# Moving two of the second gate's weight pieces ahead of the expert stream

## The chip, the cores and the metric

The kernel runs on the 8 cores of one Trainium2 chip. Each core computes its own block of 128 tokens of the output; the cores exchange nothing. The time is that of the slowest core, in microseconds on the device. It is the median of the runs of one kernel on one chip.

## The reference

One decoder block over 1024 tokens of width 1024, in float32. Two sub-layers, each modulated by a conditioning vector `c` through shift, scale and gate:

```python
mod = jax.nn.silu(c) @ w_ada[l] + b_ada[l]
shift1, scale1, gate1, shift2, scale2, gate2 = [m[:, None, :] for m in jnp.split(mod, 6, axis=-1)]
h = x * (1.0 + scale1) + shift1
...                                   # windowed attention and pooling -> mix
x = layer_norm(DEEPNORM_ALPHA * x + (1.0 + gate1) * mix, ln1_g[l], ln1_b[l])
h2 = x * (1.0 + scale2) + shift2
y = peer_ffn(h2, w_pq[l], peer_k1[l], peer_k2[l], peer_u[l], peer_v[l])
x = layer_norm(DEEPNORM_ALPHA * x + (1.0 + gate2) * y, ln2_g[l], ln2_b[l])
```

`peer_ffn` scores each token's query against two sets of 128 keys for 8 heads, takes the best 16 of the sums per head, and so picks 128 of 16384 experts per token. For each pick it forms `gelu(h2 . u)` times a softmax gate, and adds that multiple of the row `v`. `gate2` enters only in the last line: the second gate is `silu(c)` times the last 1024 columns of `w_ada`, plus a bias row.

## The kernel before

A core holds its 128 tokens on the 128 partitions. The work runs in stages: modulation pieces and the token mixing (to about 115 us), the query matmuls of the 8 heads with the first routing on VectorE, then a long stream over the 128 picks, then the last norm.

The stream: for pick `k`, GpSimd issues an indirect DMA (L418) that brings each token's own expert row, `u` and `v` together, 8 KB per token, 1 MB per pick; tokens whose expert belongs to one of 16 frequently used second keys are left out of this gather, since those rows are loaded once for all tokens. VectorE forms the dot product with `u` (`hidden`, L1199), ScalarE makes gelu, weight and a diagonal matrix of it (`weights`, L521 to L539), TensorE adds the diagonal times `v` for two picks together (`add_pair`, L794) and frees the two buffers (`slot_free`). The buffers are a ring of 15 slots (`slots`, L203), which is put together from memory that earlier stages have released: parts of the input projection (`in_slot`), of the output projection (`out_slot`), of the modulation pieces (`ada_slot`) and a spare one. `slot_of` (L376) says what GpSimd waits for at the first turn of each slot; later turns wait for the slot to be freed.

The order of the stream is written out: `ring_order` lists the events, and each event has a turn in the ring. Besides the picks there are the hot rows' `u` (UP, after the picks of `UP_AFTER`), the hot rows' `v` (DOWN, from pick 103 on) and the second gate's weights (MOD, after the picks of `MOD_AFTER`). `w_ada` for the second gate is 4 MB and comes in four pieces of 1 MB. SyncE loads each into its ring slot as soon as the slot is free (L347), and TensorE multiplies it with the broadcast `silu(c)`, eight matmul records over 128x512 for each piece (`add_modulation`, L914), summing in two banks; behind the last piece it adds the bias row (L622). ScalarE copies the result into `gate` at pick `GATE_AT`, and it is used after the last pick (L1290).

Between picks 57 and 92 TensorE has one more duty: `spread` (L890), 32 batches of four tokens that turn the gates of the hot picks into a dense matrix of weights. VectorE makes the operands (`row_ones`, L1220) and takes the results (`hot_weight`, L1238). The gathers of DOWN wait for its end (`down_ready`).

Ahead of the stream SyncE issues the eight query weights `w_pq`, 1 MB each (L343). VectorE's program there is: `route(0)`, `route_keys(1)`, `share(0)`, then `hidden(0)` to `hidden(3)`, `route_picks(1)`, `hidden(4)`, `hidden(5)`, `share(1)`, which waits for ScalarE's softmax (L519), and so on.

Of the kernel before, what the change touches and what calls it, by code (L numbers as in the profile page):

```python
# [13 lines left out]
ALU = mybir.AluOpType  # L14
# [7 lines left out]
D = 1024  # L22
DC = D // P
NB = 512
# [25 lines left out]
SHIFT1, SCALE1, GATE1, SHIFT2, SCALE2, GATE2 = range(6)  # L50
KIND_ORDER = (SCALE1, SHIFT1, GATE1, SCALE2, SHIFT2, GATE2)
PIECE_J = 2
PIECES = DC // PIECE_J
# [15 lines left out]
SLOT = 2 * D  # L69
# [10 lines left out]
RING = 15  # L80
NORM_AT = 105
UP, PICK, DOWN, MOD = "up", "pick", "down", "modulation"
UP_AFTER = (7, 7, 13, 19, 23, 29, 33, 39)
DOWN_AFTER = tuple(k | 1 for k in range(103, 103 + 2 * HOT_SLOTS, 2))
MOD_AFTER = (59, 65, 71, 77)
GATE_AT = MOD_AFTER[-1] + 3
EARLY_ROUTES, SECOND_ROUTE = 2, 3
ROUTE_AFTER = dict(zip(range(EARLY_ROUTES, PEER_HEADS), (8, 16, 24, 32, 40, 48)))
# [31 lines left out]
TURN = {event: n for n, event in enumerate(ORDER)}  # L120
# [61 lines left out]
def build(nc, d):  # L182
    with ExitStack() as ctx:
        sb = lambda n, s, t=F32: ctx.enter_context(nc.sbuf_tensor(n, s, t))
        sem = lambda n: ctx.enter_context(nc.semaphore(n))
# [4 lines left out]
        spare = sb("spare", [P, SLOT])  # L190
# [9 lines left out]
        out_slot = [wout[:, n * SLOT:(n + 1) * SLOT] for n in range(4)]  # L200
        ada_slot = [wada[:, n, :, :].rearrange("p j n -> p (j n)") for n in range(PIECES)]
        wpq = [s.rearrange("p (j n) -> p j n", j=DC) for s in (*ada_slot[0:3], *in_slot)]
        slots = [ada_slot[3], early[:, 3 * SLOT:4 * SLOT], *out_slot[0:2], spare[:, :], *ada_slot[0:3], *out_slot[2:4], *in_slot]  # L203
        hot_w = early[:, 0:HOT * P].rearrange("p (c t) -> p c t", c=HOT)
        uT = early[:, HOT * P:HOT * P + 2 * D].rearrange("p (b j e) -> p b j e", b=2, j=DC)

# [27 lines left out]
        gate = sb("gate", [P, D])  # L234
# [61 lines left out]
        order_ready, h2_turn_done, h2_moved = sem("order_ready"), sem("h2_turn_done"), sem("h2_moved")  # L296
        index_turned, index_moved, index_ready = sem("index_turned"), sem("index_moved"), sem("index_ready")
        gates_turned, gates_moved = sem("gates_turned"), sem("gates_moved")
        gate2_in = [sem(f"gate2_in{n}") for n in range(PIECES)]
        slot_free, out_ready = sem("slot_free"), sem("out_ready")  # L300
        square_ready, norms_done, rank_ready, hot_keys_done, up_ready = sem("square_ready"), sem("norms_done"), sem("rank_ready"), sem("hot_keys_done"), sem("up_ready")
# [8 lines left out]
        @block.sync  # L310
        def _(sp):
            def load_kind(kind, first=0, end=PIECES):
                for n in range(first, end):
                    if kind != KIND_ORDER[0]:
                        before = KIND_ORDER[KIND_ORDER.index(kind) - 1]
                        sp.wait_ge(ada_by_dve if on_vector(before, n) else ada_by_pe, pieces_used(before, n))
                    sp.dma_start(wada[:, n, :, :], d["w_ada"][kind, n]).then_inc(ada_in[n], 16)

            sp.dma_start(c_col[:, :], d["c"]).then_inc(c_in, 16)
            load_kind(SCALE1)  # L320
            sp.dma_start(keysT[:, :, :], d["keysT"]).then_inc(keys_in, 16)
            load_kind(SHIFT1)
            sp.dma_start(b_col[:, :, :], d["b_col"]).then_inc(b_in, 16)
            sp.dma_start(hT[:, :, :], d["xT"]).then_inc(xT_in, 16)
            for n in range(PIECES):
                js = slice(n * PIECE_J, (n + 1) * PIECE_J)
                sp.dma_start(w_qkv[:, js, :], d["w_qkv"][n]).then_inc(w_qkv_in[n], 16)
            sp.dma_start(w_pin[:, :, :], d["w_pin"]).then_inc(w_pin_in, 16)
            for dst, name in ((mix_const[:, :], "mix_const"), (w_pool[:, :, :], "w_pool"), (pool_col[:, :], "pool_scale")):
                sp.dma_start(dst, d[name]).then_inc(mix_in, 16)  # L330
            sp.dma_start(sink[:, :], d["attn_sinks"].to_broadcast([P, HEADS])).then_inc(mix_in, 16)
            load_kind(GATE1)
            for n in range(2):
                js = slice(n * DC // 2, (n + 1) * DC // 2)
                sp.dma_start(w_out[:, js, :], d["w_out"][n]).then_inc(w_out_in, 16)
            load_kind(SCALE2)
            load_kind(SHIFT2)
            for h in range(PEER_HEADS):
                if h < 3:
                    sp.wait_ge(ada_by_dve, pieces_used(SHIFT2, h))  # L340
                elif h == 3:
                    sp.wait_ge(out_done, 1)
                sp.dma_start(wpq[h], d["w_pq"][h]).then_inc(wpq_in[h], 16)  # L343
            for n in range(PIECES):
                turn = TURN[MOD, n]
                sp.wait_ge(slot_free, turn - RING + 1)
                sp.dma_start(slots[turn % RING].rearrange("p (j n) -> p j n", j=PIECE_J), d["w_ada"][GATE2, n]).then_inc(gate2_in[n], 16)  # L347
            for n, cols in enumerate(OUT_PARTS):
                sp.wait_ge(out_ready, n + 1)
                sp.dma_start(d["out"][:, cols], z[:, cols]).then_inc(out_stored, 16)  # L350
            sp.wait_ge(out_stored, 16 * len(OUT_PARTS))
# [3 lines left out]
        def _(pool):  # L355
# [20 lines left out]
            def slot_of(turn):  # L376

                if turn == 0:
                    pool.wait_ge(ada_by_pe, pieces_used(SHIFT2, PIECES - 1))
                elif turn == 1:  # L380
                    pool.wait_ge(x1_ready, 1)
                elif turn in (2, 3, 8, 9):
                    pool.wait_ge(out_done, 1)
                elif turn == 4:
                    pool.wait_ge(spare_clear, 1)
                elif turn < 8:
                    pool.wait_ge(q_done, turn - 4)
                elif turn < RING:
                    pool.wait_ge(q_done, turn - 6)
                else:  # L390
                    pool.wait_ge(slot_free, turn - RING + 1)
                return turn % RING
# [225 lines left out]
        def _(pe):  # L618
# [287 lines left out]
            def add_modulation(n):  # L906

                turn = TURN[MOD, n]
                if n == 0:
                    pe.wait_ge(by_pick_taken, 1)  # L910
                pe.wait_ge(gate2_in[n], 16)
                for j in range(PIECE_J):
                    for half in range(2):
                        last = mm(bank(half), c_rep[:, n * PIECE_J + j, :], slots[turn % RING][:, j * D + half * NB:j * D + (half + 1) * NB],  # L914
                                  start=(n == 0 and j == 0), stop=False)
                last.then_inc(slot_free, 1)
                if n == PIECES - 1:
                    bias_row(0, 0, ROW[GATE2], False)
                    bias_row(0, 1, ROW[GATE2], False).then_inc(gate_done, 1)

# [59 lines left out]
        def _(dve):  # L980
            V = nc.vector
# [202 lines left out]
            def share(h):  # L1184

                dve.wait_ge(soft_done, h + 1)
                ks = slice(h * TOPK, (h + 1) * TOPK)
                chain.link(V.reciprocal(soft_sum[:, h, 1:2], soft_sum[:, h, 0:1]))
                chain.link(V.tensor_scalar(shares[:, ks], soft[:, h, :], soft_sum[:, h, 1:2], None, ALU.mult))
                V.scalar_tensor_tensor(gates[:, ks], expert_f[:, h, :], COLD, shares[:, ks], ALU.is_lt, ALU.mult).then_inc(gates_ready, 1)  # L1190
# [60 lines left out]
            route(0)  # L1251
            route_keys(1)
            share(0)
            dve.wait_ge(h2_ready, 1)
            for k in range(STEPS):
                hidden(k)
# [115 lines left out]
```

## Time and profile before

| what | us |
| --- | --- |
| three runs, median | 550.16 |
| three runs, lowest and highest | 546.25, 552.73 |
| the profiled execution | 550.78 |
| its span, slowest core (6) | 549.0 |
| spans of the other cores, least and most | 525.4, 543.8 |
| PE busy in the span | 439.0 (80%) |
| VectorE busy | 352.3 (64%) |
| ScalarE busy | 172.2 (31%) |
| GpSimd busy | 206.0 (38%) |

The DMA engines of core 6 moved 168 MB, 306 GB/s over the whole span. Busy shares are means over stages with different limits, so the profile has to be read by stretches: a stretch whose DMA share is near 1 is bound by the transfers, one where TensorE is busy throughout and DMA is below 1 is bound by TensorE. The granted clock is a share of TensorE's full speed; 1.00 is 2.4 GHz and 0.50 is 1.2 GHz, and a value between is a mean over a stretch.

### The profile page before, as it was taken

The numbers are of one execution on the slowest core, as the hardware profiler recorded it, in microseconds if no ns is written. First come the engines' busy times: TensorE is split into PE (matmuls) and PEld (weight loads), VectorE is DVE, ScalarE is ACT, GpSimd is POOL, SyncE is SP. The second block draws the span as 40 slices with busy tenths as digits, with TensorE's granted clock in tenths as the row PEclk, the third lists the DMA queues.
The fourth block names the chain that finished last, engine by engine and source line by source line (L and its number), as shares of the span: only waits on it lengthen the run. The fifth ranks groups of instructions, "written<-read, shape, count | busy, mean of one in ns | idle before, by whom it ended". The sixth has DMA issues, their size and how long they took to land.

```text
span 549.0 us, 6943 instructions; the slowest of 8 cores (525.4 to 549.0 us)
## 1 busy us (share of the span) xinstructions
PE 439.0 (80%) x2347; PEld 241.9 (44%) x2347; DVE 352.3 (64%) x1030; ACT 172.2 (31%) x515; POOL 206.0 (38%) x184
## 2 busy tenths in 40 slices
PE   2559988959867786886746578999999979998692
PEld 0346553459845444554431134564646523332230
DVE  6750868857669884958598865764626593332355
ACT  1100270001163456534442622321222263231250
POOL 6000000211637466354423452332324587786001
PEclk9999998969999999899887687656566778879797
DMA  8999999997999999999999999998776899999961
GB/s 249 340 330 336 343 342 341 335 337 232 343 320 337 334 322 319 318 348 331 341 329 316 339 337 336 342 319 267 238 234 192 264 322 315 323 332 333 325 239 38
DMA packets 30530, 167.99 MB, mean 306 GB/s; under 512 B 7802, under 2 KB 8186, under 8 KB 12975
## 3 DMA queue, kind: packets, MB, share of 16 engines
q0 software_dynamic: 23280, 121.73, 67.1%
q1 hardware_dynamic: 7056, 45.70, 24.3%
q8 instruction: 18, 0.29, 0.2%
q10 hardware_dynamic: 160, 0.13, 0.1%
q14 instruction: 16, 0.13, 0.1%
HBM read 196.31 MB, written 0.52 MB: 359 GB/s over the span
## 4 chain that ended last, share of the span: by engine, by line
PE 44%; DMA 29%; issue 10%; DVE 10%; ACT 4%; POOL 1%; POOLq 0%; SPq 0%; DVEq 0%; another core or an unknown queue 0%; ACTq 0%
PE ps L794 15%; DMA w_in_then_mix_then_wpq<-in_uv_dram,expert_u 10%; DMA w_ada_pieces<-in_w_ada_dram 8%; PE ps L890 7%; PE ps L764 6%; DMA w_in_then_mix_then_wpq<-in_uv_dram,mixed_expert_u 6%; DMA w_out_then_wpq<-in_uv_dram,mixed_expert_u 5%; PE ps L665 3%; PE ps L721 3%; PE ps L914 3%; PE ps L903 2%; DVE w_in_then_mix_then_wpq L1199 1%; PE ps L856 1%; DVE early L1012 1%; ACT diag L441 1%
## 5 line engine op out<-in xcount | busy, mean ns | idle before, releaser
L524 ACT ACTIVATE act_u<-hid 128x1 f32<-128x1 f32 x128 | 25.6, 200 | 170.1 <-DVE w_in_then_mix_then_wpq L1199 69.2
L794 PE MATMUL ps<-w_in_then_mix_then_wpq,diag 64*64 64x512 f32 x304 | 58.6, 793 | 21.2 <-ACT diag L441 21.2
L794 PE MATMUL ps<-w_ada_pieces,diag 64*64 64x512 f32 x264 | 59.7, 761 | 14.5 <-ACT diag L441 14.5
L794 PE MATMUL ps<-w_out_then_wpq,diag 64*64 64x512 f32 x240 | 55.5, 733 | 8.4 <-ACT diag L441 8.3
L890 PEld LDWEIGHTS ps<-early 128*128 128x128 f32 x256 | 43.1, 261 | 19.8 <-issue 18.0
L418 POOL DMA_INDIRECT w_ada_pieces<-in_uv_dram,expert_u x26 | 28.8, 1107 | 47.2 <-DVE expert_u L1177 22.3
L1012 DVE SCALAR_TENSOR_TENSOR early<-w_ada_pieces,c_act,early 128x1024 f32<-128x1024 f32 x33 | 43.0, 1303 | 4.8 <-DMA w_ada_pieces<-in_w_ada_dram 3.6
L397 POOL DMA_INDIRECT w_out_then_wpq<-in_uv_dram,up_u x8 | 9.2, 1152 | 97.2 <-DVE hot_row L1092 95.1
L890 PE MATMUL ps<-early 128*128 128x16 f32 x256 | 44.2, 318 | 0.4 <-issue 0.4
L1199 DVE SCALAR_TENSOR_TENSOR w_ada_pieces<-w_ada_pieces,h 128x1024 f32<-128x1024 f32 x26 | 31.5, 1224 | 18.3 <-DMA w_ada_pieces<-in_uv_dram,expert_u 17.4
L1220 DVE TENSOR_TENSOR early<-mix_const,iota_row 128x512 f32<-128x512 f32 x32 | 22.1, 689 | 32.4 <-PE ps L890 32.4
L418 POOL DMA_INDIRECT w_in_then_mix_then_wpq<-in_uv_dram,expert_u x24 | 26.4, 1101 | 36.2 <-PE ps L794 24.2
L1199 DVE SCALAR_TENSOR_TENSOR w_in_then_mix_then_wpq<-w_in_then_mix_then_wpq,h 128x1024 f32<-128x1024 f32 x25 | 30.1, 1222 | 14.0 <-DMA w_in_then_mix_then_wpq<-in_uv_dram,expert_u 12.0
L441 ACT ACTIVATE early<-ps 128x1024 f32<-128x1024 f32 x21 | 21.5, 1023 | 54.4 <-PE ps L856 36.7
L418 POOL DMA_INDIRECT w_in_then_mix_then_wpq<-in_uv_dram,mixed_expert_u x16 | 23.5, 1467 | 28.8 <-PE ps L794 21.7
L794 PEld LDWEIGHTS ps<-w_in_then_mix_then_wpq,diag 64*64 64x64 f32 x304 | 14.0, 164 | 43.3 <-ACT diag L441 27.2
L665 PE MATMUL ps<-w_in_then_mix_then_wpq,early 128*128 128x512 f32 (+1 forms) x80 | 30.9, 548 | 0.7 <-DVE early L1027 0.7
L866 PE MATMUL ps<-h2T,early 128*128 128x128 f32 x256 | 31.0, 275 | 0.0
L794 PEld LDWEIGHTS ps<-w_ada_pieces,diag 64*64 64x64 f32 x264 | 14.4, 158 | 37.3 <-ACT diag L441 20.2
L866 PEld LDWEIGHTS ps<-h2T,early 128*128 128x128 f32 x256 | 29.8, 192 | 0.0
L1199 DVE SCALAR_TENSOR_TENSOR w_out_then_wpq<-w_out_then_wpq,early 128x1024 f32<-128x1024 f32 x15 | 18.3, 1221 | 17.4 <-DMA w_out_then_wpq<-in_uv_dram,mixed_expert_u 17.4
L418 POOL DMA_INDIRECT w_out_then_wpq<-in_uv_dram,expert_u x17 | 21.0, 1236 | 22.5 <-PE ps L794 14.0
(250 smaller groups left out, 885.6 us busy)
## 6 DMA issues: line engine op xcount, KB each, us to landing
w_ada_pieces<-in_w_ada_dram SPq DMA_DIRECT2D x22, 1024.0 KB, 10.7
w_in_then_mix_then_wpq<-in_w_pq_dram SPq DMA_DIRECT2D x5, 1024.0 KB, 21.7
w_out_then_wpq<-in_w_out_dram SPq DMA_DIRECT2D x2, 2048.0 KB, 31.8
w_in_then_mix_then_wpq<-in_w_qkv_dram SPq DMA_DIRECT2D x4, 768.0 KB, 17.1
w_ada_pieces<-in_w_pq_dram SPq DMA_DIRECT2D x3, 1024.0 KB, 8.5
w_in_then_mix_then_wpq<-in_w_pin_dram SPq DMA_DIRECT2D x1, 2048.0 KB, 25.2
early<-in_xT_dram SPq DMA_DIRECT2D x1, 1024.0 KB, 12.7
w_out_then_wpq<-in_w_ada_dram SPq DMA_DIRECT2D x1, 1024.0 KB, 11.2
```

Source lines behind the costliest of these rows:

```text
L418: pool.indirect_dma_start(slots[slot], None, d["uv"], bass.IndirectOffsetOnAxis(ap=index, axis=0), bounds_check=KEYS * KEYS - 1, oob_is_er ...
L441: copy = lambda dst, src, scale=1.0: nc.scalar.activation(dst, src, ACT.Copy, scale=scale)
L524: nc.scalar.activation(act_u[:, k:k + 1], hid[:, k:k + 1], ACT.Gelu).then_inc(gelu_done, 1)
L665: last = mm(bank(b)[:, 0:width], hT[:, j, block_of * P:(block_of + 1) * P], w[:, j, src:src + width], start=(j == 0), stop=(j == DC - 1))
L721: last = mm(bank(half), mixT[:, j, :], w_out[:, j, half * NB:(half + 1) * NB], start=(start and j == js[0]), stop=(not start and j == js[-1]))
L764: last = mm(bank(2 + e)[:, a * P:(a + 1) * P], wpq[h][:, j, a * HALF_Q:(a + 1) * HALF_Q], h2T[:, j, :], start=(j == 0), stop=(j == DC - 1))
L794: last = mm(bank(4 + 2 * r + half)[cols, :], tile_diag[rows_r, (k + c) % 8, :], slot[rows_r, D + half * NB:D + (half + 1) * NB], start=(k ...
L866: last = mm(bank(2 + c // 4 % 2)[:, (c % 4) * P:(c % 4 + 1) * P], uT[:, c % 2, j, :], h2T[:, j, :], start=(j == 0), stop=(j == DC - 1))
L890: last = mm(bank(2 + g % 2)[:, (t % GROUP) * HOT:(t % GROUP + 1) * HOT], one_row[:, b % ROW_BUFS, t % BATCH, :], one_col[:, g % 2, t % GRO ...
L1012: last = V.scalar_tensor_tensor(acc, chunk, c_j, acc, ALU.mult, ALU.add)
L1199: V.scalar_tensor_tensor(u, u, 1.0, h2_orders[order_of(k)], ALU.mult, ALU.mult, accum_out=hid[:, k:k + 1]).then_inc(hid_ready, 1)
L1220: V.tensor_tensor(one_row[:, b % ROW_BUFS, :, :], by_pick[:, 0, ts].unsqueeze(2).to_broadcast(shape), iota_row[:, :].unsqueeze(1).to_broad ...
```

## The change

Two of the four pieces, 0 and 1, leave the ring. SyncE issues them right behind the eight query weights, into the first two slots of the former output projection. VectorE multiplies and sums them, four operations over 128x1024, into the tile `gate`, between `share(0)` and the wait ahead of `hidden(0)`. TensorE adds that sum over the partitions with two matmuls by the all-ones matrix, ahead of piece 2. The pieces 2 and 3 keep turns in the ring, after picks 65 and 71; those after 59 and 77 are gone. `GATE_AT` moves from 80 to 74. The ring uses its slots in another order, and GpSimd waits at turns 7 and 10 for VectorE to have read the two early pieces.

```diff
+EARLY_MODS = 2
-MOD_AFTER = (59, 65, 71, 77)
+MOD_AFTER = (65, 71)
 GATE_AT = MOD_AFTER[-1] + 3
...
-        slots = [ada_slot[3], early[:, 3 * SLOT:4 * SLOT], *out_slot[0:2], spare[:, :], *ada_slot[0:3], *out_slot[2:4], *in_slot]
+        slots = [ada_slot[3], early[:, 3 * SLOT:4 * SLOT], spare[:, :], *ada_slot[0:3], in_slot[0], out_slot[0], *out_slot[2:4], out_slot[1], *in_slot[1:5]]
...
+            for n in range(EARLY_MODS):
+                sp.dma_start(out_slot[n].rearrange("p (j n) -> p j n", j=PIECE_J), d["w_ada"][GATE2, n]).then_inc(gate2_in[n], 16)
...
-                elif turn in (2, 3, 8, 9):
+                elif turn == 2:
+                    pool.wait_ge(spare_clear, 1)
+                elif turn < 7:
+                    pool.wait_ge(q_done, turn - 2)
+                elif turn in (7, 10):
+                    pool.wait_ge(gate_part, 1 + turn // 10)
+                elif turn in (8, 9):
                     pool.wait_ge(out_done, 1)
-                elif turn == 4:
-                    pool.wait_ge(spare_clear, 1)
-                elif turn < 8:
-                    pool.wait_ge(q_done, turn - 4)
...
             def add_modulation(n):
                 turn = TURN[MOD, n]
+                piece = EARLY_MODS + n
                 if n == 0:
                     pe.wait_ge(by_pick_taken, 1)
+                    pe.wait_ge(gate_part, EARLY_MODS)
+                    for half in range(2):
+                        mm(bank(half), ones[:, :], gate[:, half * NB:(half + 1) * NB], start=True, stop=False)
...
             share(0)
+            for n in range(EARLY_MODS):
+                dve.wait_ge(gate2_in[n], 16)
+                for j in range(PIECE_J):
+                    chunk, c_j = out_slot[n][:, j * D:(j + 1) * D], c_act[:, n * PIECE_J + j:n * PIECE_J + j + 1]
+                    if n == 0 and j == 0:
+                        last = V.tensor_scalar(gate[:, :], chunk, c_j, None, ALU.mult)
+                    else:
...
+                        last = V.scalar_tensor_tensor(gate[:, :], chunk, c_j, gate[:, :], ALU.mult, ALU.add)
             dve.wait_ge(h2_ready, 1)
             for k in range(STEPS):
                 hidden(k)
```

## Rows read from the trace of the kernel before

**Rows 1.** The page of core 6: DMA busy tenths in 40 slices.
```profile
DMA  8999999997999999999999999998776899999961
```

**Rows 2.** Spans and mean granted clocks of the cores.
```profile
core 0: 540.6 us, clock 0.829
...
core 6: 549.0 us, clock 0.852
core 7: 543.8 us, clock 0.849
```

**Rows 3.** Windows: stretch, length, busy by engine, PEclk, DMA share, GB/s.
```profile
core 0: us, PE busy (x) PEld busy (x) DVE busy (x) ACT busy (x) POOL busy (x), PEclk, DMA share, GB/s
120.00:150.00 30.00, 28.83 (x199) 28.65 (x200) 17.26 (x102) 4.20 (x12) 10.15 (x9) 0.75 0.86 268
160.00:180.00 20.00, 14.67 (x92) 6.41 (x91) 14.12 (x63) 12.44 (x33) 10.48 (x8) 0.71 0.90 305
340.00:440.00 100.00, 94.46 (x584) 48.59 (x588) 72.72 (x118) 33.87 (x118) 52.02 (x41) 0.80 0.99 338
...
core 6: us, PE busy (x) PEld busy (x) DVE busy (x) ACT busy (x) POOL busy (x), PEclk, DMA share, GB/s
120.00:150.00 30.00, 27.80 (x226) 26.96 (x226) 19.21 (x112) 4.31 (x13) 10.98 (x11) 0.94 0.87 295
160.00:180.00 20.00, 13.89 (x120) 8.61 (x112) 16.65 (x86) 9.67 (x24) 13.38 (x11) 1.00 0.98 337
340.00:440.00 100.00, 100.00 (x476) 53.91 (x475) 59.31 (x95) 24.59 (x85) 35.74 (x31) 0.63 0.81 267
...
core 7: us, PE busy (x) PEld busy (x) DVE busy (x) ACT busy (x) POOL busy (x), PEclk, DMA share, GB/s
120.00:150.00 30.00, 26.84 (x203) 25.68 (x202) 17.47 (x102) 4.00 (x11) 8.99 (x9) 0.88 0.79 257
```

**Rows 4.** The chain that ended last on core 6: start, length, what.
```profile
304.06 33.51 DMA w_in_then_mix_then_wpq<-in_uv_dram,expert_u
...
350.66 4.97 PE ps L914 x8
355.63 2.02 PE ps L890 x16
357.66 2.84 PE ps L794 x16
360.50 3.52 PE ps L890 x16
364.02 3.62 PE ps L794 x16
...
398.92 4.79 PE ps L914 x8
```

**Rows 5.** Windows of core 6, two stretches, columns as in rows 3.
```profile
384.00:399.00 15.00, 15.00 (x69) 8.72 (x65) 10.19 (x17) 4.23 (x15) 4.64 (x4) 0.50 0.75 245
413.00:436.00 23.00, 23.00 (x148) 14.32 (x151) 14.12 (x24) 6.77 (x24) 13.46 (x11) 0.71 0.73 232
```

**Rows 6.** VectorE on core 6: its group of multiply-adds, then timeline rows.
```profile
L1012 DVE SCALAR_TENSOR_TENSOR early<-w_ada_pieces,c_act,early 128x1024 f32<-128x1024 f32 x33 | 43.0, 1303 | 4.8 <-DMA w_ada_pieces<-in_w_ada_dram 3.6
...
139.92 1.22 DVE L1199 SCALAR_TENSOR_TENSOR w_ada_pieces<-w_ada_pieces,h 128x1024 f32<-128x1024 f32 x1
...
147.68 1.22 DVE L1199 SCALAR_TENSOR_TENSOR w_out_then_wpq<-w_out_then_wpq,h 128x1024 f32<-128x1024 f32 x1 [1.24 <-DMA w_out_then_wpq<-in_uv_dram,expert_u]
...
162.54 0.17 DVE L1188 RECIPROCAL soft_sum<-soft_sum 128x1 f32<-128x1 f32 x1 [4.67 <-ACT soft L519]
```

**Rows 7.** Core 6, timelines of GpSimd (POOL) and of SyncE's queue (SPq).
```profile
143.60 1.23 POOL L418 DMA_INDIRECT w_ada_pieces<-in_uv_dram,expert_u  x1 [0.30 <-issue]
145.13 0.99 POOL L418 DMA_INDIRECT w_in_then_mix_then_wpq<-in_uv_dram,expert_u  x1 [0.30 <-issue]
...
103.24 2.94 SPq L343 DMA_DIRECT2D w_in_then_mix_then_wpq<-in_w_pq_dram  x5
314.48 13.29 SPq L347 DMA_DIRECT2D w_ada_pieces<-in_w_ada_dram  x2
```

More of the change, by code:

```diff
@@ L298, in build @@
         gates_turned, gates_moved = sem("gates_turned"), sem("gates_moved")
+        gate_part = sem("gate_part")
         gate2_in = [sem(f"gate2_in{n}") for n in range(PIECES)]
@@ L343, in _ @@
                 sp.dma_start(wpq[h], d["w_pq"][h]).then_inc(wpq_in[h], 16)
-            for n in range(PIECES):
-                turn = TURN[MOD, n]
+            for n in range(EARLY_MODS):
+                sp.dma_start(out_slot[n].rearrange("p (j n) -> p j n", j=PIECE_J), d["w_ada"][GATE2, n]).then_inc(gate2_in[n], 16)
+            for n in range(len(MOD_AFTER)):
+                turn, piece = TURN[MOD, n], EARLY_MODS + n
                 sp.wait_ge(slot_free, turn - RING + 1)
-                sp.dma_start(slots[turn % RING].rearrange("p (j n) -> p j n", j=PIECE_J), d["w_ada"][GATE2, n]).then_inc(gate2_in[n], 16)
+                sp.dma_start(slots[turn % RING].rearrange("p (j n) -> p j n", j=PIECE_J), d["w_ada"][GATE2, piece]).then_inc(gate2_in[piece], 16)
             for n, cols in enumerate(OUT_PARTS):
@@ L908, in add_modulation @@
                 turn = TURN[MOD, n]
+                piece = EARLY_MODS + n
                 if n == 0:
                     pe.wait_ge(by_pick_taken, 1)
-                pe.wait_ge(gate2_in[n], 16)
+                    pe.wait_ge(gate_part, EARLY_MODS)
+                    for half in range(2):
+                        mm(bank(half), ones[:, :], gate[:, half * NB:(half + 1) * NB], start=True, stop=False)
+                pe.wait_ge(gate2_in[piece], 16)
                 for j in range(PIECE_J):
                     for half in range(2):
-                        last = mm(bank(half), c_rep[:, n * PIECE_J + j, :], slots[turn % RING][:, j * D + half * NB:j * D + (half + 1) * NB],
-                                  start=(n == 0 and j == 0), stop=False)
+                        last = mm(bank(half), c_rep[:, piece * PIECE_J + j, :], slots[turn % RING][:, j * D + half * NB:j * D + (half + 1) * NB],
+                                  start=False, stop=False)
                 last.then_inc(slot_free, 1)
-                if n == PIECES - 1:
+                if n == len(MOD_AFTER) - 1:
                     bias_row(0, 0, ROW[GATE2], False)
@@ L1253, in _ @@
             share(0)
+            for n in range(EARLY_MODS):
[5 more added lines that the diff above has]
+                    else:
+                        if j:
+                            chain.wait()
+                        else:
+                            dve.wait_ge(gate_part, n)
+                        last = V.scalar_tensor_tensor(gate[:, :], chunk, c_j, gate[:, :], ALU.mult, ALU.add)
+                    if j == PIECE_J - 1:
+                        last.then_inc(gate_part, 1)
+                    else:
+                        chain.step(last)
             dve.wait_ge(h2_ready, 1)
```

## The prediction

> **What bounds the kernel now.** I read the spans of the cores first, then the busy slices of the slowest core, then windows over three stretches on several cores, then the chain that ended last, and last the VectorE, GpSimd and SyncE timelines around the place of the edit.
>
> The time is that of the slowest core. In the profiled execution this is core 6 with 549.0 us; cores 0 and 7 follow with 540.6 and 543.8 us [rows 2]. The DMA line of the slices stands at 9 nearly everywhere, with two dents: one slice near 130 us and a row of slices from 370 to 425 us [rows 1]. So the reader should see a kernel that streams expert rows at a fixed pace and loses time only where the stream stops.
>
> The first dent is on every core. After the query weights have landed, the ring has nothing to gather until the first routing is done. Between 120 and 150 us the DMA engines of core 6 are at 0.87 of 30 us, 3.9 us idle; core 0 has 0.86 (4.2 us), core 7 0.79 (6.3 us). Between 160 and 180 us the stream thins again, because the first 15 slots come free only after the query matmuls: 0.98 on core 6 (0.4 us), 0.90 on core 0 (2.0 us) [rows 3].
>
> The second dent is only on some cores. From 340 to 440 us core 0 holds DMA at 0.99 and is bound by the stream. Core 6 is at 0.81 there with PE 100.00 us busy of 100, at a mean granted clock of 0.63 [rows 3]. Up to 337.6 us its chain is a transfer of 33.51 us; from there to about 436 us it is PE without a gap: pairs of picks, the spread of the hot weights, and pieces of the second gate [rows 4]. So two quantities matter: how early the stream comes to 340 us, and how much PE does between 340 and 440 us. Behind 440 us the stream is the bound again, and what was saved by then is kept to the end.
>
> **The change, part by part.**
>
> The two early loads. SyncE issues the last query weights by 106.2 us [rows 7]; the two pieces follow there at once, 2 MB. Core 6 moves 295 to 337 GB/s in the stretches shown and 338 on core 0 where it is saturated [rows 3]; by the latter a piece of 1.05 MB takes 3.1 us, the two 6.2 us. They are queued behind the query weights, so these come no later. They fill the idle 3.9 + 0.4 = 4.3 us of core 6, 4.2 + 2.0 = 6.2 us of core 0, and 6.2 us of core 7's 6.3. The rest (1.9 us on core 6) pushes the first gathers back.
>
> The same bytes leave the later stream. Before, piece 0, piece 1 (issued at 314.48 us) and most of piece 2 (issued 13 us later) travel ahead of the pick that lands at 337.6 us [rows 4, 7]. Now the turns of the two that remain stand where those of pieces 1 and 2 stood, so ahead of that pick travel two early pieces, piece 2 and most of piece 3: one more than before, 3.1 us. The pick comes 4.3 - 3.1 = 1.2 us earlier on core 6, and 6.2 - 3.1 = 3.1 us earlier on cores 0 and 7. For a core that is bound by the stream throughout, the total bytes are unchanged and the gain is the whole filled idle, up to 6.2 us.
>
> VectorE. Four multiply-adds over 128x1024 are added before the first dot product, 4 x 1.30 = 5.2 us (the first has no add and may be a tenth shorter) [rows 6]. They start at 139.9 us, where piece 0 is in. The first dot product moves from 139.9 to 145.1. The next three each waited for a transfer, the fourth 1.24 us before its start at 147.68, and these waits shrink: by VectorE's own order the fourth could start at 145.1 + 3 x 1.2 = 148.7, by its transfer, now 1.9 us later, at 149.6. So it starts at 149.6, 1.9 us later. Behind it are the picks of head 1, two more dot products, and then VectorE stands 4.67 us until ScalarE's softmax at 162.5 [rows 6]. That wait takes the 1.9 us in full, so I cost this part at nothing. Without that cover it would cost 1.9 us, at most the 5.2.
>
> GpSimd. The gather at 143.6 now waits for the first sum (139.9 + 2.6 = 142.5 us), the one at 145.13 for the second, 145.1 us [rows 6, 7]. Queued behind these are all later gathers, but the next ones wait for query matmuls that are not touched, and megabytes are in flight. On a core whose VectorE comes later both the sums and the gathers move together. Price zero, upper bound 2 us where a sum is late. The other exchanged slots are free when their turn comes: the spare one from the start, the three former piece slots and the first input slot after the first four query products, which are done by then.
>
> TensorE. The piece behind pick 59 goes; it ran ahead of 337.6 us, to where the chain is a transfer [rows 4], so PE waited for the stream after it and it is worth nothing by itself. Behind 65 and 71 a piece stays, now pieces 2 and 3. The piece behind 77 goes: 4.79 us [rows 4]. Two matmuls with the all-ones matrix come ahead of piece 2; a matmul of this shape is two records, and a piece of eight took 4.97 us, so four take 2.5 us [rows 4]. The two bias rows move from behind 77 to behind 71 and stay the same. Net 4.8 - 2.5 = 2.3 us less in the stretch bound by PE.
>
> That is at the clock of these rows, and the clock answers to the work. After the piece at 350.66 a spread takes 2.02 and a pair 2.84 us, then they are back at 3.52 and 3.62 [rows 4]: a dense piece buys 2.3 us for what follows it. With one piece fewer this is lost between nothing and 2.3 us. I take half, 1.15. PE's part is then worth 1.2 us, with 0 and 2.3 as ends.
>
> Sum for core 6: 1.2 + 1.2 = 2.4 us. For core 7, also thinned in that stretch: 3.1 + 1.2 = 4.3. For core 0 and its like: up to 6.2. The profiled execution took 550.78 us, 1.8 more than its span and 0.6 more than the median of 550.16; with core 6 setting it, it becomes 548.4. Which core sets the others is not shown. Taking core 6's 2.4 and the 5.5 us of the stream-bound ones with equal weight gives 4.0, and from the median 546.2 us.
>
> **The rivals.**
>
> *The slowest core is one that the stream binds.* Cores 0 and 7 are only 8.4 and 5.2 us behind core 6 [rows 2]. Then the gain is 5.5 to 6.2 us: 544.3. Against it: core 6 leads clearly in the one execution shown.
>
> *The clock stays up.* The two blocks that remain are longer than a bare piece (7.4 and 7.2 us), and the piece with bias rows ending at 406 us was followed by 23 us at 0.71, where before it 15 us ran at 0.50 [rows 5]. If both blocks do this, the 15 us and a similar stretch at 360 us (the 3.52 and 3.62 of [rows 4], 14 us) shrink to 29 x 0.50 / 0.71 = 20.4, 8.6 us less; core 6 comes to 538, core 7 sets the time, 541.
>
> *Nothing changes.* PE's saving is given back in clock, and the earlier start is eaten by later first gathers: core 6 keeps 549. Then 549.5 to 551.5. For it: 2.4 us is small, and PE, not the stream, binds the slowest core.
>
> *Slower: the clock stays down.* From 413 to 436 us core 6 ran at 0.71 right after the piece that is now removed [rows 5]. If this stretch runs at 0.50, the 1.2 GHz level, it takes 23 x 0.71 / 0.50 = 32.7 us, 9.7 more. Less the 1.2 of the earlier start and the 2.3 of matmuls this is +6.2 us: 556.4. It decides once the mean of the stretch falls below 0.62 (23 x 0.71 / 0.62 = 26.3, which eats the 3.5). The Trainium skill, TensorE: Matmul & The Clock Gate, Part 1: The HAM clock gate, says that the half-rate state is the default and that sustained activity releases it; by that, taking dense matmuls out of a stage that is cold most of the time costs clock, and the traces agree so far as the 2.02 us against 3.52 us go. Against it: the clock also rises and falls there without any piece nearby.
>
> **How the numbers follow.** Forecast as summed (545 to 548): 0.38. Stream-bound core: 0.20. Clock up: 0.12. Nothing: 0.18. Clock down: 0.12. One per cent, 5.5 us, is about what a measurement of this kernel can tell from no change. Faster by more (below 544.7): clock up, half of the stream-bound case and a little of the forecast, 0.29. Slower by more (above 555.7): most of clock down, 0.09. Between: 0.62. The range reaches from 539, which leaves out only the far end of clock up, to 554, which cuts the upper part of clock down.
>
> **What would show it.** SyncE issues two piece loads by 107.5 us; the share between 120 and 150 us rises to 0.95 or more on every core. The first dot product starts near 145 us and the ones of head 0 lose their waits, while the wait for the softmax near 162 us shrinks from 4.7 to about 2.8 us. Cores that stay at 0.99 between 340 and 440 us end 3 to 6 us earlier. On a core like 6 PE is still full from 340 us on, with two pieces there instead of three. I am wrong if the early stretch stays idle, if the gathers behind the sums are late by more than 2 us, or if the mean clock between 340 and 440 us moves by more than 0.05 on the slowest core: then the clock, not the edit, sets the result.

## The result and the profile after

| | before | after |
|---|---|---|
| median on the chip of the comparison | 548.88 us (546.25 to 552.73) | 544.12 us (542.83 to 545.27) |
| ratio, 95% interval | | 0.989 [0.985, 0.993] |
| profiled execution | 550.78 us | 545.27 us |
| slowest core of it, its span | core 6, 549.0 us | core 4, 543.5 us |

The changed kernel is faster by 4.8 us between the medians, by 1.1% in the ratio. Another core sets the time of the profiled execution. These are spans and granted clocks of the cores that answer to [rows 2], and the DMA slices of core 4 that answer to [rows 1]:

```profile
core 0: 537.2 us, clock 0.885
...
core 4: 543.5 us, clock 0.873
...
core 6: 540.6 us, clock 0.892
core 7: 539.5 us, clock 0.875
```

```profile
DMA  7999999999999999999999999999999999999951
```

Both dents are gone: the one near 130 us and the row of slices between 370 and 425 us. The windows that answer to [rows 3], with the slowest core of this execution added (columns as there: PE, PEld, DVE, ACT, POOL busy, PEclk, DMA share, GB/s):

```profile
core 0: us, PE busy (x) PEld busy (x) DVE busy (x) ACT busy (x) POOL busy (x), PEclk, DMA share, GB/s
120.00:150.00 30.00, 27.03 (x209) 26.20 (x208) 18.18 (x101) 4.12 (x13) 8.06 (x8) 0.89 0.96 312
...
core 4: us, PE busy (x) PEld busy (x) DVE busy (x) ACT busy (x) POOL busy (x), PEclk, DMA share, GB/s
120.00:150.00 30.00, 29.14 (x237) 28.98 (x238) 15.53 (x99) 4.66 (x14) 7.13 (x8) 0.91 0.99 309
...
340.00:440.00 100.00, 94.51 (x564) 51.68 (x568) 73.53 (x119) 33.04 (x116) 46.46 (x38) 0.78 0.97 315
...
core 6: us, PE busy (x) PEld busy (x) DVE busy (x) ACT busy (x) POOL busy (x), PEclk, DMA share, GB/s
120.00:150.00 30.00, 29.53 (x247) 29.34 (x247) 15.94 (x99) 4.46 (x14) 8.23 (x8) 0.93 1.00 311
...
340.00:440.00 100.00, 82.20 (x550) 41.79 (x549) 73.36 (x117) 33.21 (x116) 57.89 (x46) 0.90 0.99 333
```

Between 120 and 150 us the share rose from 0.87 to 1.00 on core 6 and from 0.86 to 0.96 on core 0. From 340 to 440 us core 6 is a different core: PE is busy for 82.2 us where it was full, at a clock of 0.90 where it was 0.63, and DMA stands at 0.99 where it was 0.81. The edit took about 2 us of matmuls from that stretch (a piece of 4.79 us less, the all-ones matmuls of 2.97 us more), so its matmuls alone can't have freed 18 us; what goes with the difference is the clock. On core 4, the slowest of this execution, PE is busy for 94.51 us of the 100 at a clock of 0.78, and DMA stands at 0.97.

VectorE on core 4, around the sums (answers to [rows 6]; L1269 and L1275 are the sums, L1209 is the dot product):

```profile
146.99 0.75 DVE L1269 TENSOR_SCALAR gate<-w_out_then_wpq,c_act 128x1024 f32<-128x1024 f32 x1 [4.73 <-DMA w_out_then_wpq<-in_w_ada_dram]
147.78 1.28 DVE L1275 SCALAR_TENSOR_TENSOR gate<-w_out_then_wpq,c_act,gate 128x1024 f32<-128x1024 f32 x1
152.88 2.60 DVE L1275 SCALAR_TENSOR_TENSOR gate<-w_out_then_wpq,c_act,gate 128x1024 f32<-128x1024 f32 x2 [3.82 <-DMA w_out_then_wpq<-in_w_ada_dram]
155.40 1.22 DVE L1209 SCALAR_TENSOR_TENSOR w_ada_pieces<-w_ada_pieces,h 128x1024 f32<-128x1024 f32 x1
...
169.00 0.15 DVE L1198 RECIPROCAL soft_sum<-soft_sum 128x1 f32<-128x1 f32 x1
```

VectorE waits 4.73 us for piece 0 and 3.82 us for piece 1. The first dot product starts at 155.40 us; before, it stood at 144.10 us on this core and at 139.92 us on core 6. The wait for the softmax, 6.08 us on this core before, is gone. GpSimd and SyncE on the same core (answers to [rows 7]):

```profile
144.41 0.99 POOL L424 DMA_INDIRECT w_in_then_mix_then_wpq<-in_uv_dram,expert_u  x1 [0.30 <-issue]
149.85 0.99 POOL L424 DMA_INDIRECT w_out_then_wpq<-in_uv_dram,expert_u  x1 [4.46 <-DVE gate L1275]
156.28 1.20 POOL L424 DMA_INDIRECT w_out_then_wpq<-in_uv_dram,expert_u  x1 [5.44 <-DVE gate L1275]
```

```profile
106.50 3.38 SPq L345 DMA_DIRECT2D w_in_then_mix_then_wpq<-in_w_pq_dram  x5
109.92 1.25 SPq L347 DMA_DIRECT2D w_out_then_wpq<-in_w_ada_dram  x2
```

So the issue of gathers stands for 4.46 and 5.44 us. The chain that ended last even runs through a sum (start, length, what):

```profile
110.43 42.43 DMA w_out_then_wpq<-in_w_ada_dram
152.88 1.29 DVE gate L1275
...
324.60 28.19 DMA w_in_then_mix_then_wpq<-in_uv_dram,mixed_expert_u
352.81 1.24 DVE w_in_then_mix_then_wpq L1209 x2
355.04 3.69 PE ps L800 x16
358.73 2.97 PE ps L920 x4
361.70 3.43 PE ps L924 x8
365.13 1.69 PE ps L896 x16
366.82 1.88 PE ps L800 x16
...
386.23 3.52 PE ps L896 x16
389.75 3.62 PE ps L800 x16
...
426.43 1.90 PE ps L896 x16
428.35 1.12 DVE early L1248
```

One reads off: piece, sum, gather, and the end of the kernel. That suggests a cost of the sums which the experiments do not bear out. The chain names who came last, not how much shorter the time would be without it. From 355.04 to 428.33 us it is TensorE without a gap, as core 6's chain was from about 338 to 436 us in the kernel before.

**How runs are compared below.** The time is a maximum over eight cores, and each core's clock differs between executions. The eight spans of the two profiled executions have the same mean, 539.2 us before and 539.4 after, so this pair alone shows nothing of the gain. Beside each ratio I therefore give a *core mean*: for each core number, the mean span over the executions in which that core's mean clock was 0.87 or more, kernel minus before on the same chip, averaged over the cores; ± is two standard errors. The ratios, and the core means of runs 1 to 8, leave out the executions in which the cores of one die ran together at a lower clock and took some per cent longer; runs 9 to 12 are from a chip where most executions were like that, and their core means take all. Runs 1 to 4 are from one chip and runs 5 to 8 from another.

### The profile page after: what moved, and what is told of

It is laid out like the page before. It is cut to its first block, busy times and chain, and to the rows that moved or that the text cites. A ratio compares the mean times of both kernels' runs of the same rounds, so it can differ in the third digit from the quotient of the medians.

```text
span 543.5 us, 6924 instructions; the slowest of 8 cores (534.9 to 543.5 us)
## 1 busy us (share of the span) xinstructions
PE 417.9 (77%) x2335; PEld 232.8 (43%) x2335; DVE 354.1 (65%) x1034; ACT 172.0 (32%) x515; POOL 209.5 (39%) x184
## 4 chain that ended last, share of the span: by engine, by line
DMA 44%; PE 24%; DVE 15%; issue 9%; POOL 4%; ACT 2%; SPq 1%; POOLq 0%; DVEq 0%
DMA w_ada_pieces<-in_w_ada_dram 11%; PE ps L800 11%; DMA w_in_then_mix_then_wpq<-in_uv_dram,mixed_expert_u 10%; DMA w_out_then_wpq<-in_w_ada_dram 8%; DMA w_out_then_wpq<-in_uv_dram,mixed_expert_u 6%; PE ps L896 5%; DMA w_ada_pieces<-in_uv_dram,expert_u 5%; DMA w_in_then_mix_then_wpq<-in_uv_dram,expert_u 4%; DVE early L1022 3%; PE ps L671 3%; DVE w_in_then_mix_then_wpq L1209 2%; DVE z L1183 2%; PE ps L924 1%; DVE w_ada_pieces L1209 1%; PE ps L862 1%
## 5 line engine op out<-in xcount | busy, mean ns | idle before, releaser
L800 PE MATMUL ps<-w_in_then_mix_then_wpq,diag 64*64 64x512 f32 x312 | 69.4, 802 | 24.2 <-ACT diag L447 24.2
L800 PE MATMUL ps<-w_ada_pieces,diag 64*64 64x512 f32 x264 | 53.9, 680 | 17.4 <-ACT diag L447 17.4
L800 PE MATMUL ps<-w_out_then_wpq,diag 64*64 64x512 f32 x240 | 48.7, 745 | 15.0 <-ACT diag L447 15.0
L896 PEld LDWEIGHTS ps<-early 128*128 128x128 f32 x256 | 37.6, 232 | 20.4 <-issue 10.8
L1209 DVE SCALAR_TENSOR_TENSOR w_in_then_mix_then_wpq<-w_in_then_mix_then_wpq,h 128x1024 f32<-128x1024 f32 x26 | 31.5, 1222 | 19.4 <-DMA w_in_then_mix_then_wpq<-in_uv_dram,expert_u 19.2
L424 POOL DMA_INDIRECT w_ada_pieces<-in_uv_dram,expert_u x24 | 26.3, 1095 | 45.5 <-DVE expert_u L1187 22.1
L896 PE MATMUL ps<-early 128*128 128x16 f32 x256 | 39.1, 296 | 3.0 <-DVE early L1230 3.0
L424 POOL DMA_INDIRECT w_in_then_mix_then_wpq<-in_uv_dram,expert_u x26 | 29.7, 1141 | 28.2 <-PE ps L800 15.2
L800 PEld LDWEIGHTS ps<-w_in_then_mix_then_wpq,diag 64*64 64x64 f32 x312 | 16.8, 168 | 49.7 <-ACT diag L447 31.3
L1209 DVE SCALAR_TENSOR_TENSOR w_ada_pieces<-w_ada_pieces,h 128x1024 f32<-128x1024 f32 x24 | 29.1, 1221 | 10.1 <-DMA w_ada_pieces<-in_uv_dram,expert_u 10.1
L1209 DVE SCALAR_TENSOR_TENSOR w_out_then_wpq<-w_out_then_wpq,h 128x1024 f32<-128x1024 f32 x19 | 23.1, 1222 | 15.1 <-DMA w_out_then_wpq<-in_uv_dram,expert_u 15.1
L424 POOL DMA_INDIRECT w_out_then_wpq<-in_uv_dram,mixed_expert_u x15 | 19.4, 1290 | 29.3 <-PE ps L800 24.7
```

What stands on the lines that cost most here:

```text
L424: pool.indirect_dma_start(slots[slot], None, d["uv"], bass.IndirectOffsetOnAxis(ap=index, axis=0), bounds_check=KEYS * KEYS - 1, oob_is_er ...
L800: last = mm(bank(4 + 2 * r + half)[cols, :], tile_diag[rows_r, (k + c) % 8, :], slot[rows_r, D + half * NB:D + (half + 1) * NB], start=(k ...
L896: last = mm(bank(2 + g % 2)[:, (t % GROUP) * HOT:(t % GROUP + 1) * HOT], one_row[:, b % ROW_BUFS, t % BATCH, :], one_col[:, g % 2, t % GRO ...
L1209: V.scalar_tensor_tensor(u, u, 1.0, h2_orders[order_of(k)], ALU.mult, ALU.mult, accum_out=hid[:, k:k + 1]).then_inc(hid_ready, 1)
```

## The experiments

**The theories.** S (stream): the gain is DMA time that stood idle and is now filled. T (TensorE): it is matmul work that left the stretch after 340 us. O (order): it is the other order of the slots. Beside them stands a question on cost: what do the late sums and the gathers behind them take back?

**1. The changed kernel again.**

> The changed kernel once more, on the same chip as the next three. Theory S (the two early loads fill idle DMA time at 120 to 150 us, the stream runs earlier, about 5 us) and theory P (TensorE has two pieces less and one short sum more at 340 to 440 us) both expect a ratio of 0.988 to 0.993, 4 to 6.5 us less than the kernel before.

Measured: 539.51 us against 545.36, ratio 0.988 [0.983, 0.993], core mean −4.9 ± 0.9 us. The gain stands and is now sized per core.

**2. The changed kernel without the sums.**

```diff
-                    pool.wait_ge(gate_part, 1 + turn // 10)
+                    pool.wait_ge(gate2_in[turn // 10], 16)
...
-            for n in range(EARLY_MODS):
-                dve.wait_ge(gate2_in[n], 16)
...
```

> The changed kernel without VectorE's four multiply-adds and without its waits for the two early pieces; GpSimd waits for the landings in their place, TensorE sums a stale gate tile, so the second gate is wrong and the loads alone stay. Theory V (the first dot product, which moved from 140 to 155 us, and GpSimd's 4.5 and 5.4 us of waits give back part of the gain): 1.5 to 4 us faster than the changed kernel, first dot product near 143 us. Theories S and P: equal to the changed kernel within 1 us, because the stream is saturated from 145 us on whether or not VectorE is late.

Measured: 538.16 us, 0.987 [0.982, 0.991], core mean −5.1 ± 0.7 us. Without the four sums and all waits for them the kernel gains the same. The sums cost 0.2 ± 1.1 us, although the chain goes through one. The first dot product comes at 146.9 us (median of the cores), where 143 was expected and the changed kernel has 154.3.

**3. TensorE's work put back.** The two matmuls with the all-ones matrix are left out as well.

```diff
+                    if n in (59, 77):
+                        pe.wait_ge(by_pick_taken, 1)
...
+                        for j in range(PIECE_J):
+                            for half in range(2):
+                                mm(bank(half), c_rep[:, j, :], h2[:, half * NB:(half + 1) * NB], start=(j == 0), stop=(n == 77 and j == 1))
```

> The changed kernel with TensorE's removed work put back: eight matmul records on a resident tile behind picks 59 and 77 as before, the short all-ones sum left out; the loads stay early, the second gate is wrong. Theory S: keeps nearly all of the gain, 0 to 1.2 us slower than the changed kernel. Theory P: all or most is gone, 3 to 6 us slower than the changed kernel, near the kernel before.

Measured: 539.16 us, 0.989 [0.984, 0.993], core mean −4.2 ± 0.7 us.

**4. TensorE's work alone taken out of the kernel before.**

```diff
-                for j in range(PIECE_J):
+                if n in (0, PIECES - 1):
+                    last = mm(bank(0)[:, 0:16], c_rep[:, n * PIECE_J, :], slots[turn % RING][:, 0:16], start=(n == 0), stop=(n == 0))
+                for j in range(PIECE_J if 0 < n < PIECES - 1 else 0):
```

> The kernel before with all four pieces loaded as before through the ring, but the first and the last of them not multiplied (one record over 16 columns in place of eight over 512), so the second gate is wrong and only TensorE's work is less. Theory S: no gain beyond 0 to 2.3 us. Theory P: 3 to 6 us faster than the kernel before. Clock theory (a dense piece keeps TensorE's clock up): slower than before by up to 6 us.

Measured: 546.22 us, 1.001 [0.998, 1.004], core mean −0.1 ± 0.7 us. The two runs agree: with the work put back 4.2 of 4.9 us stay, and with the work alone removed nothing comes. T falls as the main cause on cores with a clock of 0.87 or more. Its share reads 0.7 ± 1.1 us in the one run and 0.1 ± 0.7 us in the other.

**5. The order alone.**

```diff
-        slots = [ada_slot[3], early[:, 3 * SLOT:4 * SLOT], *out_slot[0:2], spare[:, :], *ada_slot[0:3], *out_slot[2:4], *in_slot]
+        slots = [ada_slot[3], early[:, 3 * SLOT:4 * SLOT], spare[:, :], *ada_slot[0:3], in_slot[0], out_slot[0], *out_slot[2:4], out_slot[1], *in_slot[1:5]]
```

> The kernel before with the other order of the 15 slots alone; all four pieces in the ring as before. Theory S (filled idle time): no change, within 1 us. Rival O (the order of the slots lets GpSimd issue the first gathers sooner or later and is itself the gain): 3 to 6 us faster, or, if it hurts, 1 to 3 us slower.

Measured: 544.0 us against 543.01 on another chip, 1.002 [0.999, 1.004], core mean −0.2 ± 0.7 us. O falls.

**6. Two more megabytes, in the gap.** The edit of run 5 with the two early loads added, while all four pieces still come in the later stream.

```diff
+            for n in range(2):
+                sp.dma_start(out_slot[n].rearrange("p (j n) -> p j n", j=PIECE_J), d["w_ada"][GATE2, n]).then_inc(early_in[n], 16)
```

> The kernel before with the other slot order and two added loads of 1 MB behind the query weights, which nothing uses; all four pieces still come through the ring, so 2 MB more are moved. Theory S: the idle 4.3 to 6.2 us take up most of the 6.2 us of the two loads, so 0 to 2 us slower than before. If the idle time can't be used (the pace of the stream is set elsewhere): 5 to 6.5 us slower.

Measured: 545.72 us, 1.005 [1.003, 1.008], core mean +1.7 ± 0.6 us. At the price of the full stream, 3.1 us each, two pieces are 6.2 us. They cost 1.7 (2.0 ± 0.8 against run 5, which has the same order), so 4.2 to 4.5 us of them went where nothing was moved before. That is the gain of the change within its error, as far as the price of 6.2 us, an estimate from the stream's rate, holds.

**7. One early piece.**

```diff
-EARLY_MODS = 2
-MOD_AFTER = (65, 71)
+EARLY_MODS = 1
+MOD_AFTER = (59, 65, 71)
```

> The changed kernel with only piece 0 early; pieces 1 to 3 in the ring behind picks 59, 65 and 71. Theory S: one piece is 3.1 us of idle time on every slow core, so half of the gain or a little more, 0.992 to 0.995. If only the last part of the second piece counted, or the rest of the edit, this would be near 1.000 or near the changed kernel's 0.988.

Measured: 539.62 us, 0.994 [0.991, 0.997], core mean −3.9 ± 0.7 us. The first piece brings most of it, the second about 1 us, which the intervals do not separate from nothing; the changed kernel itself was not run on this chip, so its −4.9 comes from run 1. A gap that fills up looks like this, but the 3.9 us are more than the 3.1 us that one piece takes.

**8. The loads ahead of the last five query weights, the sums ahead of the first routing.**

```diff
+                    for n in range(EARLY_MODS):
+                        sp.dma_start(out_slot[n].rearrange("p (j n) -> p j n", j=PIECE_J), d["w_ada"][GATE2, n]).then_inc(gate2_in[n], 16)
...
-            route(0)
-            route_keys(1)
-            share(0)
```

> The changed kernel with the two early loads issued ahead of the query weights of heads 3 to 7 instead of behind all, and VectorE's four operations ahead of the first routing, where VectorE waits 8 us for the first scores. Theory S: the bytes in front of the stream are the same, the idle time is filled just as well: equal to the changed kernel, and faster by what VectorE's and GpSimd's waits cost it, 0 to 1.5 us. Rival: the query weights come 6 us later and TensorE waits for them, or the sums delay the first routing: slower than the changed kernel by 1 to 5 us.

Measured: 538.64 us, 0.994 [0.990, 0.997], core mean −4.7 ± 0.5 us. VectorE of its slowest core, core 1:

```profile
120.66 0.75 DVE L1266 TENSOR_SCALAR gate<-w_out_then_wpq,c_act 128x1024 f32<-128x1024 f32 x1 [1.73 <-DMA w_out_then_wpq<-in_w_ada_dram]
...
126.85 2.60 DVE L1272 SCALAR_TENSOR_TENSOR gate<-w_out_then_wpq,c_act,gate 128x1024 f32<-128x1024 f32 x2 [4.12 <-DMA w_out_then_wpq<-in_w_ada_dram]
129.37 0.48 DVE L1140 MAX8 vals<-score 128x8 f32<-128x128 f32 x2
```

The sums are done 26 us sooner than on core 4 above, and the gathers can no longer wait for them, since the routing now comes behind the sums. The gain is the same within the errors, against the changed kernel on the chip of run 1. This is the second witness that the late sums cost little, and it is no better version.

**9 and 10. Both again on a third chip.**

> The changed kernel once more, beside the next three on their chip. All theories: 0.985 to 0.994 of the kernel before.

> The variant with the two loads ahead of the query weights of heads 3 to 7 and VectorE's sums ahead of the first routing, beside the changed kernel itself. Theory S: the same time within 1.5 us, since the same bytes go ahead of the stream and the same idle time is filled. Theory V (VectorE's and GpSimd's waits near 150 us cost the changed kernel something): 1 to 2 us faster than it. If the first routing is held up by the sums, which ended at 125 to 128 us where the first scores come at 126: 1 to 2 us slower.

Measured: 545.24 us, 0.981 [0.968, 0.994], and 545.55 us, 0.997 [0.984, 1.009]. The kernel before scattered here from 541.95 to 562.75 us in 29 runs, so these intervals are wide, and the second tells nothing by itself. The core means are −4.8 ± 0.9 and −4.2 ± 0.9 us. The changed kernel repeats; the variant is again not shown to be better.

**11. The two megabytes left out.**

```diff
-            for n in range(EARLY_MODS):
-                sp.dma_start(out_slot[n].rearrange("p (j n) -> p j n", j=PIECE_J), d["w_ada"][GATE2, n]).then_inc(gate2_in[n], 16)
...
-                    pool.wait_ge(gate_part, 1 + turn // 10)
+                    pool.wait_ge(out_done, 1)
```

> The changed kernel with pieces 0 and 1 neither loaded nor summed, so 2 MB less are moved in all and the second gate is wrong. Theory S: the early loads ran in idle time but for their rest, so leaving them out brings 0 to 3 us over the changed kernel. If a megabyte costs its 3.1 us wherever it is loaded: 6 us faster than the changed kernel, and the edit's gain had another cause.

Measured: 543.11 us, core mean −6.1 ± 1.1 us (two of its cores count with one execution each, so the ± is too small). That is the price of two pieces in the full stream (6.2 us) within its error, and 1.4 ± 1.0 us more than the changed kernel on this chip. So of the 6 us that these bytes cost at their old place, some 1.4 remain at the new one, which agrees with run 6 from the other side.

**12. The two loads issued late.** Run 2's kernel, but SyncE first waits for the first routing.

```diff
+            sp.wait_ge(route_ready, 1)
```

> The changed kernel without VectorE's sums (as in the run that left them out), and SyncE issues the two early loads only once the first routing has delivered its indices, so the time before the first gathers stays idle while the same bytes move, the ring has the same order and TensorE the same work; the second gate is wrong. Theory S: most of the gain is lost, 0.996 to 1.002 of the kernel before, 3 to 6 us slower than the changed kernel. If the gain came from the ring having two turns less or from TensorE's work: it stays at 0.985 to 0.992.

Measured: 543.98 us, 0.992 [0.986, 0.998], core mean −2.5 ± 0.9 us, against −4.8 ± 0.9 for the changed kernel on this chip; the difference is 2.2 ± 0.9 us. The issue of the loads and the window on core 6:

```profile
133.62 0.80 SPq L348 DMA_DIRECT2D w_out_then_wpq<-in_w_ada_dram  x2
```

```profile
120.00:150.00 30.00, 28.02 (x219) 26.80 (x219) 15.85 (x100) 4.21 (x13) 10.84 (x10) 0.94 0.92 314
```

The same bytes, the same matmuls and the same order, issued 24 us later (109.92 us in the changed kernel on core 4): the gap is filled in part, and about half the gain is there. This speaks for S, but less than was expected of it: S was to lose 3 to 6 us and to stand at 0.996 to 1.002, and 0.992 lies at the edge of what was expected without S.

It holds only for cores whose clock was 0.87 or more. On cores below that, over all executions, this kernel is 8.8 ± 1.4 us below the kernel before and the changed kernel 8.2 ± 1.9 (7.3 and 7.3 once a straight line takes out the difference in clock). There the late issue costs nothing that can be measured, and the gain of both is larger than the gap. The medians over all executions, 543.98 and 545.24 us, don't show the loss either. What binds those cores is open.

**The gap against the gain.** From the packets of each profiled execution I took the time that the DMA engines stood idle (the stretch less their mean busy time), as a mean over eight cores (us):

| kernel | idle 112 to 150 | idle 150 to 200 | filled, against 5.5 | gain to expect by S | core mean |
|---|---|---|---|---|---|
| before | 4.3 | 1.2 | | | |
| changed | 1.0 | 0.4 | 4.1 | 4.1 | −4.9 (run 1) |
| run 1 | 0.4 | 0.5 | 4.6 | 4.6 | −4.9 |
| run 2 | 0.2 | 0.8 | 4.5 | 4.5 | −5.1 |
| run 3 | 0.6 | 0.4 | 4.5 | 4.5 | −4.2 |
| run 6 | 0.6 | 0.5 | 4.4 | 4.4 − 6.2 = −1.8 | +1.7 |
| run 7 | 0.8 | 0.7 | 4.0 | 4.0 | −3.9 |
| run 8 | 0.3 | 1.0 | 4.2 | 4.2 | −4.7 |
| run 9 | 0.2 | 1.0 | 4.3 | 4.3 | −4.8 |
| run 12 | 2.6 | 0.7 | 2.2 | 2.2 | −2.5 |
| run 11 | 3.7 | 0.6 | 1.2 | 1.2 + 6.2 = 7.4 | −6.1 |
| run 4 | 3.1 | 1.5 | 0.9 | 0.9 | −0.1 |
| run 5 | 3.2 | 0.7 | 1.6 | 1.6 | −0.2 |

Seven kernels, from the changed one to run 12, follow S within 0.8 us. But the 5.5 us that they are measured against are of one execution. Runs 4, 5 and 11 leave the gap open too, and have 4.6, 3.9 and 4.3 us. The mean of the four is 4.6. Against that, run 7 fills 3.1 us, just the time of its one piece, where 4.0 would be more than one piece can fill. The two-piece kernels fill 3.2 to 3.7 us and run 12 fills 1.3. Then the seven kernels are each 0.6 to 1.5 us faster than S says (run 7 gains 3.9 for 3.1, run 12 2.5 for 1.3, run 6 loses 1.7 for 2.7). So S accounts for some 3 to 4 of the 4.9 us. Where the rest comes from is open; runs 4 and 5, which gain 0.1 and 0.2 us, say only that it is neither TensorE's work by itself nor the order by itself.

## Why the prediction was right or wrong

**The gap and what fills it: right in its mechanism, a little large in size.** Two loads issued by 109.92 + 1.25 = 111.2 us filled the idle stretch, and the share between 120 and 150 us is 0.95 or more on every core (0.95 to 1.00; 0.96 on core 0, 1.00 on core 6). The forecast had 107.5 us; the 4 us had no effect on the filling. The stream-bound core was to gain 5.5 to 6.2 us. Over the cores it was 4.9 ± 0.9. The term took the idle time of cores 0 and 7 (6.2 us) for all such cores; the mean of the eight is 5.5 in that execution and 4.6 over four kernels with the gap open, of which 3.2 to 3.7 were filled. The term was sized too large by that step, and the gain came nearer to it than the filled time does.

**The term of TensorE: over-sized.** I put 1.2 us on it, 0 to 2.3. Run 4 shows 0.1 ± 0.7 and run 3 leaves 0.7 ± 1.1. The all-ones matmuls took 2.97 us on core 4, not 2.5. It would count only where PE bounds the slowest core, and that picture of core 6 from 340 us on (PE 100.00 of 100 us) did not come back on that core. In the profiled execution of the changed kernel the same core has PE at 82.2 us in the same stretch. On cores whose clock was below 0.87 both the changed kernel and run 12 gained more, 8.2 ± 1.9 and 8.8 ± 1.4 us; whether TensorE's work counts there is open, and no run separates it.

**The forecast as summed: missed.** It gave core 6's 2.4 us half the weight and came to 4.0 us, 546.2. The first rival, that the slowest core is one which the stream binds, has 544.3 us to the measured 544.12, but that closeness is luck. Both times were counted from 550.16 us, and the kernel before took 548.88 in the comparison. As a gain, 4.8 us lie between the forecast's 4.0 and the rival's 5.5 to 6.2, and the core mean of 4.9 ± 0.9 does not choose. The step that failed is that core 6, which led clearly in the one execution shown, was taken as the slowest core: a slowest core was read from a single profile. The rival isn't confirmed in its mechanism either: the chain of core 4, the slowest after, is TensorE from 355.04 to 428.33 us, with the DMA share between 340 and 440 us at 0.97 where core 6 had 0.81. So its stream lost about 3 us there where core 6's lost 19. The signs for core 6 failed: PE was not full on it, and the mean clock between 340 and 440 us went from 0.63 there to 0.90, or to 0.78 on the core that is now slowest, where 0.05 was the bound beyond which the clock was to decide; the gain nevertheless came from the edit, since it stands between cores of like clock in runs 1 and 9.

**VectorE: cost right at zero, timing wrong.** I let the sums start at 139.9 us, with piece 0 in, and the first dot product at 145.1. Piece 0 was waited for until 146.99 us on core 4 and piece 1 until 152.88, and the dot product came at 155.40. The median over the cores is 154.3 us, against 142.9 before. What was missed is that the pieces share the DMA engines with the gathers, which are issued from 136 us on. These are the two queues on core 4 in three stretches, 137 to 140, 140 to 143 and 143 to 147 us (q1 carries the query weights and behind them the two loads, q0 the gathers; packets, MB, share of the 16 engines' time):

```profile
q1 hardware_dynamic: 147, 1.08, 96.0%
q0 software_dynamic: 3, 0.00, 0.1%
...
q1 hardware_dynamic: 97, 0.68, 62.9%
q0 software_dynamic: 57, 0.37, 38.6%
...
q1 hardware_dynamic: 97, 0.72, 52.6%
q0 software_dynamic: 109, 0.61, 45.9%
```

Alone, q1 takes 96% of the engines; once the gathers run, it takes 53%. The 1.08 + 0.68 + 0.72 = 2.48 MB are more than the two pieces, so query weights were still on their way at 137 us. Piece 1 came 152.88 − 146.99 = 5.9 us after piece 0, not 3.1. With this goes what the Trainium skill, DMA: Bandwidth & Descriptors, Queues, rings and completion order, says: each DMA engine takes turns between the queues that have work for it, a packet at a time. The shares of 52.6 and 45.9% agree with it. The 4.67 us of softmax wait were to shrink to 2.8 and vanished, so the cover that I named was used up. On core 4 it just sufficed: the step behind the softmax comes at 169.00 us, and came at 169.24 before. On core 6 it comes at 166.07 us and came at 162.54. By run 2 that still cost nothing beyond its ± of 1.1 us.

**GpSimd: the bound of 2 us was passed, and it did not matter.** The waits are 4.46 and 5.44 us, and I had written that I would be wrong if the gathers behind the sums came more than 2 us late. They did, and run 2, which has no such waits, gained 5.1 ± 0.7 us to 4.9 ± 0.9. The reason that I gave, megabytes in flight, fits the windows: DMA on core 4 stays busy through both waits, since the gathers issued before them take long to land (a median of 16 to 23 us from issue).

```profile
146.00:149.00 3.00, 3.00 (x29) 3.00 (x28) 1.98 (x2) 0.77 (x2) 0.00 (x0) 1.00 1.01 322
149.00:152.00 3.00, 3.00 (x29) 3.00 (x28) 0.06 (x1) 0.77 (x2) 0.99 (x1) 1.00 0.94 309
152.00:155.00 3.00, 3.00 (x29) 3.00 (x28) 2.08 (x2) 0.00 (x0) 0.00 (x0) 1.00 1.04 347
155.00:158.00 3.00, 0.42 (x4) 0.23 (x3) 3.00 (x6) 2.05 (x3) 1.42 (x2) 1.00 0.96 339
```

**The clock rivals.** Neither "clock up" (541) nor "clock down" (556.4) came. No run shows the removed dense piece setting the clock. In the chain of core 4 above, the same spread and picks take 1.69 and 1.88 us behind one piece and, from 386 us on, 3.52 and 3.62. The rule cited with "clock down" was worth a rival, but run 4, which removes two dense pieces and adds nothing, stays at −0.1 ± 0.7 us.

## What to carry to other kernels

In a kernel whose DMA share is near 1, look for the stretch where it isn't, and move bytes from the full part into it: here the same 2 MB cost about 6 us in the full stream (6.2 by the stream's rate, 6.1 ± 1.1 in run 11) and 1.4 to 2.0 us in the gap. Read the slowest core's bound against the other cores before a term is hung on it, since the next execution may have another slowest core. A late issuer need not cost anything while the transfers that it has already issued keep the engines busy, even where the chain that ended last runs through it. Measure an idle stretch in more than one execution before its filling is set against a gain: here one gave 5.5 us and three others 3.9 to 4.6.

## What was not expected of the hardware

- Loads of 1 MB on one queue (query weights and pieces), at 96% of the engines when alone on core 4, fell to 53% beside row gathers, and a piece then took 5.9 us instead of 3.1.
- Core 6 had a mean granted clock of 0.63 from 340 to 440 us in the execution before and 0.90 in the one after. The two differ by about 2 us of matmuls there.
- A multiply by a column over 128x1024 (0.75 us) is little over half of a multiply-add of the same shape (1.28 to 1.30 us); a tenth less was estimated.
